# HGRN levels: two successive levels' products in one burst, and sample turns on whole tiles

## What was changed

Keys and queries get two buffers each, and `hg_side` names the one that a level reads. VectorE writes the scaled half of a level into the buffer that the next level reads; where that is the other buffer, ScalarE copies the half that keeps its values (`kept_halves`, for levels 2, 4 and 6). With that, TensorE issues levels 0 and 1, 2 and 3, 4 and 5, 6 and 7 in one burst each, in banks 4 to 7, with `ahead(5)` between bursts where there were two or three blocks between levels; the semaphore `lvl_mm` counts bursts. VectorE scales for two levels after a burst, then picks from both, then evicts and makes the next weight remainder. ScalarE's copies of the diagonal blocks wait for the last level's keys. The samples' values and keys (32 tokens twice) are followed by zeros up to 128 columns, so that their transposes and the samples' product with `hg_ats` use 128 rows. Two semaphores of other layers are merged into `pool_in`.

```diff
@@ -304,8 +304,9 @@
         ar.take(shared)
         hg_sgp, hg_sgn, hg_qs, hg_qr = (ar.take(NT) for _ in range(4))
-        hg_v, hg_gs = ar.take(NT + NS_TOK), ar.take(NT)
-        hg_f, hg_q, hg_qp, hg_ks = (ar.take(w) for w in (NT, NT, NT, NT + NS_TOK))
+        hg_v, hg_gs = ar.take(NP_TOK + P), ar.take(NT)
+        hg_f, hg_q = ar.take(NT), ar.take(NT)
+        hg_qp, hg_ks = zip(*((ar.take(NT), ar.take(w)) for w in (NT, NP_TOK + P)))
         hg_d = ar.take(NT)
         hg_at, hg_ats = ar.take(NP_TOK), ar.take(NS_TOK)
@@ -318,6 +319,10 @@
         hg_s0 = ar.take(NB * P)
         hg_qx, hg_os = ar.take(NB * (NS_TOK + TB)), ar.take(P)
+        assert ar.at <= ff_end
+        hg_side = (0, 0, 0, 1, 1, 0, 0, 1)
+        hg_bank = (4, 5, 6, 7, 4, 5, 6, 7)
         ar = Arena(arena_t, ARENA)
         ar.take(at_shared)
@@ -751,7 +756,7 @@
                 def value_turn(h, bank):
                     for c in range(NCH):
                         pe.transpose(PS[:, bank, c * P:(c + 1) * P], hg_v[:, c * P:(c + 1) * P], const("ident"))
-                    pe.transpose(PS[0:2 * NS_TOK, bank + 1, 0:P], hg_v[:, NP_TOK:NT + NS_TOK], const("ident")).then_inc(S(L + "vt_mm"), 1)
+                    pe.transpose(PS[:, bank + 1, 0:P], hg_v[:, NP_TOK:NP_TOK + P], const("ident")).then_inc(S(L + "vt_mm"), 1)
                 def mix(h, more, hand=False):
@@ -768,35 +773,37 @@
                         pe.wait_ge(S(L + "dr_v"), h + 1 + 1)
                         pe.wait_ge(S(L + "state"), h + 1)
                         value_turn(h, 6)
-                        ahead(3)
+                        ahead(4)
                     else:
                         pe.wait_ge(S(L + "state"), h + 1)
                     pe.wait_ge(S(L + "vt_ev"), h + 1)
-                    for n in range(LEVELS):
-                        if n:
-
-                            ahead(3 if n in (1, 4) else 2)
-                        pe.wait_ge(S(L + "lvl"), h * (LEVELS + 1) + n + 1)
-                        q = hg_q if n == 0 else hg_qp
-                        for c in range(NCH):
-                            mm = level_products(n, 4 + n % 2, c, hg_ks[:, c * P:(c + 1) * P], q[:, c * P:(c + 1) * P])
-                        if n <= 2:
-                            mm = pe.matmul(PS[0:NS_TOK, 7 - n % 2, 0:NS_TOK], hg_ks[:, NP_TOK:NT],
-                                           q[:, NP_TOK:NT], start=True, stop=True)
+                    for j2 in range(LEVELS // 2):
+                        if j2:
+                            ahead(5)
+                        for n in (2 * j2, 2 * j2 + 1):
+                            pe.wait_ge(S(L + "lvl"), h * (LEVELS + 1) + n + 1)
+                            if j2 and n % 2:
+                                pe.wait_ge(S(L + "kept"), h * (LEVELS // 2 - 1) + j2)
+                            k, q = hg_ks[hg_side[n]], hg_q if n == 0 else hg_qp[hg_side[n]]
+                            for c in range(NCH):
+                                mm = level_products(n, c, k[:, c * P:(c + 1) * P], q[:, c * P:(c + 1) * P])
+                            if n <= 2:
+                                mm = pe.matmul(PS[0:NS_TOK, hg_bank[n], P:P + NS_TOK], k[:, NP_TOK:NT],
+                                               q[:, NP_TOK:NT], start=True, stop=True)
                         mm.then_inc(S(L + "lvl_mm"), 1)
                         if not more:
-
-                            for m, c in {3: ((0, 0),), 4: ((0, 1),), 5: ((0, 2),), 6: ((1, 0),), 7: ((1, 1), (0, 3))}.get(n, ()):
-                                out_block(m, c)
-                            if n == 1:
+                            if j2 == 0:
                                 project(h, 4 * KC - 2, 4 * KC)
+                            else:
+                                for m, c in (((0, 0), (0, 1)), ((0, 2), (0, 3)), ((1, 0), (1, 1)))[j2 - 1]:
+                                    out_block(m, c)
                     ahead(1)
                     pe.wait_ge(S(L + "lvl"), (h + 1) * (LEVELS + 1))
                     for c in range(NCH):
-                        pe.transpose(PS[:, 6, c * P:(c + 1) * P], hg_ks[:, c * P:(c + 1) * P], const("ident"))
-                    pe.transpose(PS[0:2 * NS_TOK, 7, 0:P], hg_ks[:, NP_TOK:NT + NS_TOK], const("ident")).then_inc(S(L + "kt_mm"), 1)
+                        pe.transpose(PS[:, 4, c * P:(c + 1) * P], hg_ks[1][:, c * P:(c + 1) * P], const("ident"))
+                    pe.transpose(PS[:, 5, 0:P], hg_ks[1][:, NP_TOK:NP_TOK + P], const("ident")).then_inc(S(L + "kt_mm"), 1)
                     ahead(1)
                     if not more:
@@ -828,13 +835,13 @@
                         rows = slice(b % 4 * NS_TOK, (b % 4 + 1) * NS_TOK)
                         pe.matmul(PS[rows, 5, P:2 * P], hg_qx[:, b * NS_TOK:(b + 1) * NS_TOK], hg_s0[:, b * P:(b + 1) * P],
                                   start=b < 4, stop=b > 4, skip_group_check=True)
-                    pe.matmul(PS[0:NS_TOK, 5, P:2 * P], hg_ats[0:NS_TOK, :], hg_vts[0:NS_TOK, :], start=False, stop=True,
+                    pe.matmul(PS[0:NS_TOK, 5, P:2 * P], hg_ats, hg_vts, start=False, stop=True,
                               skip_group_check=True).then_inc(S(L + "smp_mm"), 1)
                     for c in range(NCH):
                         cs = slice(c * P, (c + 1) * P)
                         pe.matmul(PS[:, 4, cs], hg_vt[:, cs], hg_at[:, cs], start=True, stop=c == 0)
                         if c:
-                            pe.matmul(PS[:, 4, cs], hg_s[:, (c - 1) * P:c * P], hg_qp[:, cs], start=False, stop=True)
+                            pe.matmul(PS[:, 4, cs], hg_s[:, (c - 1) * P:c * P], hg_qp[1][:, cs], start=False, stop=True)
                     if not more:
                         out_block(1, 5)
@@ -1655,30 +1663,53 @@
                 def value_turned(h, bank):
                     act.wait_ge(S(L + "vt_mm"), h + 1)
                     act.activation(hg_vt, PS[:, bank, :], ACT.Copy)
-                    act.activation(hg_vts[0:2 * NS_TOK, :], PS[0:2 * NS_TOK, bank + 1, 0:P], ACT.Copy).then_inc(S(L + "vt_ev"), 1)
+                    act.activation(hg_vts, PS[:, bank + 1, 0:P], ACT.Copy).then_inc(S(L + "vt_ev"), 1)
+                def kept_halves(h, n):
+                    a, b = hg_side[n], hg_side[n + 1]
+                    size, blk = NT if n <= 2 else NP_TOK, 1 << (n - 1)
+                    def half(buffer, which):
+                        return buffer[:, 0:size].rearrange("p (m a b) -> p m a b", a=2, b=blk)[:, :, which, :]
+                    act.wait_ge(S(L + "lvl"), h * (LEVELS + 1) + n + 1)
+                    act.activation(half(hg_qp[b], 0), half(hg_qp[a], 0), ACT.Copy)
+                    act.activation(half(hg_ks[b], 1), half(hg_ks[a], 1), ACT.Copy).then_inc(S(L + "kept"), 1)
                 def mix(h, more, hand=False):
                     if more:
                         value_turned(h, 6)
-                        raw(h + 1, 0)
-                        raw(h + 1, 1)
+                        kept_halves(h, 2)
+                        done(base, h + 1, 0)
+                        hg_split(layer, h + 1, 2)
+                        kept_halves(h, 4)
+                        raw(h + 1, 0, split=False)
+                        done(base, h + 1, 1)
+                        hg_split(layer, h + 1, 3)
+                        kept_halves(h, 6)
+                        raw(h + 1, 1, split=False)
                     else:
                         for c in range(2):
                             high(L, V_HG + j, o3, hh, c)
-                        act.wait_ge(S(L + "lvl_mm"), h * LEVELS + 1)
-                        for c in range(2, KC - 2):
+                        kept_halves(h, 2)
+                        for c in range(2, 4):
                             high(L, V_HG + j, o3, hh, c)
+                        kept_halves(h, 4)
                         raw(h, 3)
+                        for c in range(4, KC - 2):
+                            high(L, V_HG + j, o3, hh, c)
+                        kept_halves(h, 6)
                         high(L, V_HG + j, o3, hh, KC - 2)
-                    act.wait_ge(S(L + "lvl"), h * (LEVELS + 1) + SMALL + 2)
+                    act.wait_ge(S(L + "lvl"), (h + 1) * (LEVELS + 1))
                     for ts in hg_blocks:
                         act.activation(hg_at[ts, :].rearrange("p (c t) -> p c t", c=NCH)[:, :, ts],
                                        hg_atc[ts, :].rearrange("p (c t) -> p c t", c=NCH), ACT.Copy)
                     act.wait_ge(S(L + "kt_mm"), h + 1)
-                    act.activation(hg_kt, PS[:, 6, :], ACT.Copy)
-                    act.activation(hg_kts[0:2 * NS_TOK, :], PS[0:2 * NS_TOK, 7, 0:P], ACT.Copy).then_inc(S(L + "kt_ev"), 1)
+                    act.activation(hg_kt, PS[:, 4, :], ACT.Copy)
+                    act.activation(hg_kts[0:2 * NS_TOK, :], PS[0:2 * NS_TOK, 5, 0:P], ACT.Copy).then_inc(S(L + "kt_ev"), 1)
                     if hand:
                         raw(h + 1, 2)
```

(103 more changed lines are left out.)

## The program it belongs to

```python
def step(S, xs):
    qc, kc, vc, gc = xs
    b = jnp.cumsum(gc, axis=2)
    rel = jnp.where(causal, b[:, :, :, None, :] - b[:, :, None, :, :], -jnp.inf)
    A = jnp.einsum('bhtk,bhtsk,bhsk->bhts', qc, jnp.exp(rel), kc)
    o = (jnp.einsum('bhtk,bhkv->bhtv', qc * jnp.exp(b), S)
         + jnp.einsum('bhts,bhsv->bhtv', A, vc))
    b_last = b[:, :, -1]
    S = (jnp.exp(b_last)[..., None] * S
         + jnp.einsum('bhsk,bhsv->bhkv', kc * jnp.exp(b_last[:, :, None, :] - b), vc))
    return S, o
...
q, fz, i, g = jnp.split(h @ w_in, [HG_FDIM, 2 * HG_FDIM, 2 * HG_FDIM + D_MODEL], axis=-1)
f = lb + (1.0 - lb) * jax.nn.sigmoid(fz)
log_f = jnp.log(jnp.maximum(f, HG_F_MIN))
k = (1.0 - lb) * jax.nn.sigmoid(-fz)
q = jax.nn.silu(q.astype(f32))
...
o = o.reshape(B, T, D_MODEL).astype(h.dtype) * jax.nn.sigmoid(g)
return rms_norm(o, g_norm) @ w_out, S
```

## Where the time went without the edit

| what | value |
|---|---|
| time, median of 3 runs | 3186.03 us (3185.42 to 3190.77) |
| span of the profiled execution | 3189.4 us |
| TensorE matmul busy | 3084.1 us, 97% |
| TensorE weight load busy | 2862.0 us, 90% |
| VectorE busy | 1910.9 us, 60% |
| ScalarE busy | 1107.8 us, 35% |
| GpSimd busy | 130.8 us, 4% |
| HGRN projections and output (L650), busy | 952.7 us |
| granted TensorE clock | 9 tenths or more in all 40 slices |

### Profiler output for the unedited kernel

One profiled execution on the slowest core, in us unless ns is written; L12 is line 12 of the kernel. 1 busy time (PEld: TensorE's weight loads), 2 busy tenths in 40 slices (PEclk: granted clock), 3 DMA queues, 4 the chain that ended last, 5 costly groups with the idle time before them and its releaser, 6 DMA issues.

```text
span 3189.4 us, 76176 instructions
## 1 busy us (share of the span) xinstructions
PE 3084.1 (97%) x31972; PEld 2862.0 (90%) x31972; DVE 1910.9 (60%) x3366; ACT 1107.8 (35%) x1825; POOL 130.8 (4%) x247
## 2 busy tenths in 40 slices
PE   8999999999999999997998998999999999999998
PEld 7998999999887999997997777999999888899997
DVE  6777654556666554555547886653555767764454
ACT  4223322233555322222336665321233223332222
POOL 0000000001322000000000000000000000000000
PEclk9999999999999999999999999999999999999999
DMA  3322222233443222222220001222222222222222
GB/s 130 101 87 76 87 91 87 86 100 98 135 128 113 87 85 90 85 98 68 74 74 12 21 25 29 86 87 91 86 94 85 88 87 88 81 86 99 80 93 73
DMA packets 104594, 268.99 MB, mean 84 GB/s; under 512 B 12802, under 2 KB 45954, under 8 KB 104146
## 3 DMA queue, kind: packets, MB, share of 16 engines
q1 hardware_dynamic: 91346, 228.54, 21.9%
q0 software_dynamic: 13056, 37.64, 3.5%
HBM read 247.61 MB, written 18.52 MB: 83 GB/s over the span
## 4 chain that ended last, share of the span: by engine, by line
PE 83%; DVE 9%; ACT 3%; DVEq 3%; issue 2%; DMA 0%; SPq 0%; ACTq 0%
PE ps L650 21%; PE ps L659 14%; PE ps L661 9%; PE ps L662 9%; PE ps L663 9%; PE ps L660 7%; PE ps L1143 3%; PE ps L1121 2%; PE ps L743 1%; DVE cell L2468 1%; DVE arena_r L2114 1%; PE ps L808 1%; PE ps L1153 1%; PE ps L996 1%; DVEq L2084 1%
## 5 line engine op out<-in xcount | busy, mean ns | idle before, releaser
L650 PE MATMUL ps<-arena_r 128*128 128x272 f32 x6816 | 952.7, 296 | 40.9 <-DVE arena_r L2605 15.2
L650 PEld LDWEIGHTS ps<-arena_r 128*128 128x128 f32 x6816 | 884.7, 191 | 85.8 <-issue 55.6
L1565 ACT ACTIVATE arena_r<-ring 128x1024 fp32r<-128x1024 f32 (+1 forms) x240 | 275.2, 1147 | 832.8 <-PE ps L663 819.2
L659 PE MATMUL ps<-hb_r,arena_r 128*128 128x480 f32 x1408 | 536.4, 381 | 3.3 <-DVE arena_r L2139 3.0
L661 PE MATMUL ps<-hb_r,arena_r 128*128 128x304 f32 x1408 | 427.1, 303 | 0.0
L663 PE MATMUL ps<-hb_r,arena_r 128*128 128x304 f32 x1408 | 425.3, 302 | 0.0
L662 PE MATMUL ps<-hb_r,arena_r 128*128 128x304 f32 x1408 | 425.2, 302 | 0.0
L660 PE MATMUL ps<-hb_r,arena_r 128*128 128x240 f32 x1408 | 383.9, 273 | 0.0
L2139 DVE TENSOR_TENSOR arena_r<-ring,arena_r 128x1024 fp32r<-128x1024 f32 (+1 forms) x240 | 318.3, 1326 | 49.2 <-ACT arena_r L1565 49.1
L2168 DVE TENSOR_TENSOR arena<-ps,rstd 128x544 f32<-128x544 f32 x176 | 127.4, 724 | 332.0 <-PE ps L663 331.7
L661 PEld LDWEIGHTS ps<-hb_r,arena_r 128*128 128x128 f32 x1408 | 264.7, 188 | 41.5
(11 more groups left out here) (433 smaller groups left out, 4321.4 us busy)
## 6 DMA issues: line engine op xcount, KB each, us to landing
ring<-in_w_up SPq DMA_DIRECT2D x176, 512.0 KB, 3.4
ring<-in_w_mix SPq DMA_DIRECT2D x112, 512.0 KB, 3.5
ring<-in_w_down SPq DMA_DIRECT2D x64, 704.0 KB, 4.1
arena<-in_hg_s POOLq DMA_DIRECT2D x16, 512.0 KB, 3.8
out_hg_so<-arena POOLq DMA_DIRECT2D x16, 512.0 KB, 2.9
ring<-in_w_hgout SPq DMA_DIRECT2D x16, 512.0 KB, 3.5
arena<-in_cache_k SPq DMA_DIRECT2D x128, 64.0 KB, 1.9
arena<-in_cache_v POOLq DMA_DIRECT2D x128, 64.0 KB, 2.3
```

Source lines behind the costliest of these rows:

```text
L650: mm = pe.matmul(PS[:, 2 * a + hf, 0:HALF], part[:, ws], rhs[:, o:o + HALF], start=start and n == 0, stop=stop and n == 2)
L659: pe.matmul(both(a), wide, parts[:, :, c, 0:TA], start=start, stop=False, skip_group_check=True)
L1565: act.activation(wh[n % 2][:, 0:width], ring[:, k * SLOT:k * SLOT + width], ACT.Copy)\
```

## Timing with the edit

Run time went up by 0.55%.

The changed kernel took 3210.18 us (median of 4 runs, 3198.24 to 3214.05), and the kernel before 3188.4 us in the same comparison (3185.42 to 3196.75). The ratio is 1.0055, with a 95% interval from 1.0042 to 1.0068: slower by 13 to 22 us. The two medians alone are 21.8 us apart, as the four runs of the changed kernel scatter over 16 us. Counted from the 3186.03 us that the forecast started from, a ratio of 1.0055 is 3203.6 us, where 3195 us was forecast. The execution that was profiled was the fastest of the four, with 3196.7 us of span.

A forecast was written before the change was run, and what follows sets the result against it. TensorE was taken to set the pace in looped heads. +1.7 +0.4 -0.3 -1.0 = +0.8 us a head, 0.7 kept, over fourteen heads about +10 us, the two last near zero: 3195 us, range 3174 to 3207.

The forecast's parts named there:

- The wait: TensorE ahead of the third burst, at the third unit's first projection block: about 1.7 us a head, where there was none.
- the bursts: TensorE entering levels in looped heads: four entries of eight go, about 0.14 us each, saving 0.56 us a head.
- the sample product: TensorE's idle 0.20 us before and 0.20 us after this product both go on whole tiles, saving 0.4 us a head.
- the last heads: The two last heads are bound by VectorE, whose work stays the same: change near zero.
- ScalarE's diagonal copies: Four copies, 1.26 us, start after the last level's keys and push the key eviction: state products about 0.4 us later.
- the wait ahead of the key turn: TensorE's short wait before the key turn goes as the diagonal copies move later: 0.3 us less a head.
- The half copies: ScalarE's new half copies in a looped head fit into its idle time; no time was added for them.
- The sum: Per looped or handed-over head: +1.7 +0.4 -0.3 -1.0 = +0.8 us, of which 0.7 us was kept.

## Review

### Why the prediction was right in the cause and short in the size

The forecast was slower by about 10 us, from 3186 to 3195 us, by a wait of TensorE that the change creates in each of 14 heads and that outweighs what the bursts save. The change made the kernel slower by 0.55% (0.42% to 0.68%), 13 to 22 us. The wait, which is the cause, was forecast at the right place and nearly at its size; three other terms were sized wrongly (the bursts, the sample product, the last heads), and a fall of TensorE's clock was not in the sum. A head's length, below, is the time from one turn of its values to the next head's.

**The main cause.** With five blocks of projections handed out between bursts, the first block of the next head's third unit stands ahead of the third burst. It needs the unit's low weights (`hg_rest`), and VectorE makes these only after the second burst, behind two levels of scaling, the picks and an eviction. TensorE waits 1.62 us for it in each of the 14 heads that have a next head, 22.9 us in all. With only that eviction and remainder moved one burst earlier, where VectorE was idle for 1.68 us, the wait vanished, a head fell from 36.54 to 34.64 us, and the kernel took 3171.54 us, 0.69% less than before the change. With a wait of 1.45 us of the same kind put into the kernel before the change, which has no bursts, that kernel took 3209.77 us in place of 3189.57 us.

**The wait, term by term.** The forecast was 1.7 us: VectorE 4.8 us against four blocks of 3.1 us. The profile shows 1.62 us of idle time, but the row counts it from the modelled end of the last matmul. Between weight loads it is 1.84 us, and moving the remainder gave back 1.90 us a head. This step held, a little short. In the kernel before, the remainder ended only 0.07 us ahead of the block that needs it (238.96 and 239.03), so there was next to no slack to spend.

**The entry into a level.** The forecast put 0.14 us on each of four entries saved, 0.56 us a head, from the idle time of the weight loads ahead of a level. Too low by half: with the levels of a pair put apart again a head took 35.77 in place of 34.64 us, so bursts save 1.13 us. From start to start, twelve projection matmuls ahead of a level take 1.70 us where 0.127 us each make 1.52, which is 0.18 us an entry, and 64 level matmuls in one burst take 0.69 us where two bursts of 32 take 2 x 0.39 us. The idle time of one row is not the cost of a switch; the distance between starts is. The Trainium skill, TensorEngine Tiling (Array Packing), Key Properties, says: "Mode switching requires drain", and that this means another tiling mode and not another tile of the same one. The traces agree as far as they go: the weight loads of two levels on 128x32 tiles follow one another without idle time, and between projections on 128x128 tiles and a level 0.15 us are idle (237.75 to 237.90). The number format changes at that place too, but it is not what the idle time comes from: the key turns have the levels' format on the projections' tiles, and their weight loads begin (252.34) before the last projection's has ended (252.39). Not all of the 0.18 us is the tile shape, though: by the distance of starts, six projections ahead of the key turns take 0.85 us where 0.127 us each make 0.76, so 0.09 us is paid there too.

**The sample product.** The forecast was that both idle times of 0.20 us around it vanish. Only the one ahead did; the full rows gave 0.13 us, and with 32 rows put back a head was 0.14 us longer. The product keeps its 32 output columns, so it now has the tile shape of what comes ahead of it (128x32), and not that of what follows (128x128, with 0.20 us of idle time left). By the rule in the same section of the Trainium skill, the first of these two places changes no mode and needs no drain, and the second does; the idle times of 0 and 0.20 us agree.

**ScalarE's diagonal copies.** The forecast was about 0.4 us more, and 0.3 us less for the wait ahead of the key turn. The wait ahead of the key turn is gone, and without the later wait of the copies a head was 0.33 us shorter. This held. The half copies fit into idle time, as forecast.

**The sum.** Measured terms, each from the one kernel that differs in it, and the key turn's from its rows: +1.90 for the late remainder, +0.33 for the copies, -1.13 for the bursts, -0.13 for the rows, -0.29 for the key turn: +0.68 us a head, and the heads show 36.54 - 35.86 = +0.68. The forecast had +0.7. It met the head's length partly by luck, because errors cancelled: too little for the bursts against too much for the rows, and too little for the wait. Fourteen heads make 9.5 us.

**What the forecast missed.** The time rose by 17.5 us at the middle of its interval, and 9.5 us are the heads' lengths. One part of the rest is TensorE's clock. In four profiled runs of kernels with the 1.62 us wait (the changed one twice, once with the diagonal copies issued early, once with the sample product on 32 rows) 13 of 56 such heads have a stretch at half clock and are 1.5 us longer. All thirteen stretches stand in the thirty projection matmuls behind the third burst, the next long piece after the wait, which then take 5.1 to 5.6 us in place of 4.02. In the kernel before and in the two with the early remainder it is 0 of 42. Two to four heads a run make 3 to 6 us. That the wait is what brings the clock down is not shown: with the wait of 1.45 us put into the kernel before, it is 0 of 14, and the kernel before has such a stretch in a last head (302.30 to 304.65, granted clock 0.50).

The last heads of the two layers were forecast near zero. They took 31.05 to 33.11 us in place of 31.25 us, at the lower end where no half clock fell into them. So in its two profiled runs the changed kernel lost 12.4 and 15.3 us in its 14 heads and 1.5 and 1.7 us in the last two, 14 to 17 us in all, which is within the interval. What remains, up to some 4 us at its middle, was not assigned: the part between the two layers' heads, 2137 us in the kernel before, took 2130 and 2134 us in these two runs, and the granted clock differs between runs of one kernel, with the times (the changed kernel: 3198.24 us at 0.991, 3213.23 us at 0.986).

### What to carry to other kernels

Blocks of foreground work that fill the time between dependent steps carry dependencies of their own: when they are handed out in other portions, look up which block now comes first behind which step, and what another engine must have done by then. Here one line, moved to where VectorE was idle, turned a loss of 0.55% into a gain of 0.69%. Look also at how much slack such a dependency had: here it was 0.07 us. And cost a switch between two kinds of matmul by the distance between starts with and without it, not by the idle time of a single row.

### What the runs showed of the hardware that I had not expected

- A wait of 1.62 us in each head was followed, in 13 of 56 heads, by a stretch at half clock that cost 1.5 us more, with the granted clock at 0.71 from 245.28 to 250.60 us in the head shown. A wait of 1.45 us in the kernel before, in the same 14 heads, was followed by none. What makes the difference stays open. The Trainium skill, TensorE: Matmul & The Clock Gate, Part 1, says that "the default state is throttled, and activity releases the throttle"; the traces agree as far as that all thirteen falls stand behind the wait, and that none of the 42 heads without it has one.
- A pass from projections on 128x128 tiles to level products on 128x32 tiles and back costs about 0.28 us (1.13 us for four of them), more than the 0.14 us between the weight loads. Into key turns, which stay on 128x128 tiles, the entry costs 0.09 us where it costs 0.18 us into a level.
- Copying half of the keys and queries on ScalarE in each second level, with two buffer pairs, cost no time: with the levels apart a head took 35.77 us, against 35.86 us before the change.
